# Moving one weight ring by 64 bytes within its 128-byte grid

**Profile.** How to read it: one execution, slowest core, us unless ns; L and a number is a source line. 1 busy time by engine, 2 the same in 40 slices (tenths; PEclk the granted TensorE clock), 3 DMA queues, 4 the chain that set the end, 5 groups by cost and what they waited for, 6 DMA issues and landing times. The chain is left out here.

```text
span 1919.0 us, 26969 instructions
## 1 busy us (share of the span) xinstructions
PE 1880.6 (98%) x10366; PEld 1583.1 (82%) x10366; DVE 786.4 (41%) x1395; ACT 731.9 (38%) x1201; POOL 959.1 (50%) x552
## 2 busy tenths in 40 slices
PE   7999999999999999999999999999999999999998
PEld 4998888888888878978578888888886988876998
DVE  5666543544344235545744101010146871227223
ACT  4324324422221245455846222222254332458235
POOL 2535653555554445475533555554353444557652
PEclk9999999999999999999999999999999999999999
DMA  9555543566656422225522333333232344321232
GB/s 353 163 169 163 169 157 103 180 183 188 194 177 211 140 88 79 80 89 144 159 69 78 99 96 92 96 99 96 80 97 66 90 104 106 88 83 39 69 105 93
DMA packets 222678, 236.71 MB, mean 123 GB/s; under 512 B 15248, under 2 KB 182968, under 8 KB 222312
## 3 DMA queue, kind: packets, MB, share of 16 engines
q1 hardware_dynamic: 217744, 219.31, 37.6%
q10 hardware_dynamic: 4824, 15.88, 2.5%
HBM read 232.36 MB, written 2.79 MB: 123 GB/s over the span
## 5 line engine op out<-in xcount | busy, mean ns | idle before, releaser
L862 POOL TENSOR_TENSOR w_lo<-raw,w_hi 128x1024 fp32r<-128x1024 f32 (+1 forms) x296 | 722.1, 2452 | 493.7 <-ACT w_hi L855 478.8
L1600 PE MATMUL acc<-hh,w_hi 128*128 128x512 f32 (+1 forms) x1472 | 552.4, 375 | 8.8 <-POOL w_lo L862 4.5
L1600 PE MATMUL acc<-hh,w_lo 128*128 128x512 f32 (+1 forms) x1472 | 546.3, 371 | 0.0
L1600 PE MATMUL acc<-hl,w_hi 128*128 128x512 f32 (+1 forms) x1472 | 546.0, 371 | 0.0
L855 ACT ACTIVATE w_hi<-raw 128x1024 fp32r<-128x1024 f32 (+1 forms) x292 | 304.2, 1052 | 404.2 <-DMA raw<-in_ffn_w_down 156.5
L1600 PEld LDWEIGHTS acc<-hh,w_hi 128*128 128x128 f32 x1472 | 277.4, 188 | 66.6 <-issue 16.6
L1600 PEld LDWEIGHTS acc<-hh,w_lo 128*128 128x128 f32 x1472 | 277.4, 188 | 48.2
L1600 PEld LDWEIGHTS acc<-hl,w_hi 128*128 128x128 f32 x1472 | 277.6, 189 | 46.0 <-issue 0.2
L2190 DVE SCALAR_TENSOR_TENSOR ada_wide<-ada_raw,c_act,ada_wide 128x1024 f32<-128x1024 f32 x84 | 153.6, 1829 | 147.0 <-DMA ada_raw<-in_ada_w 116.8
L1600 PE MATMUL acc<-w_hi,hh 128*128 128x256 f32 x672 | 192.0, 286 | 0.0
L1600 PE MATMUL acc<-w_hi,hl 128*128 128x256 f32 x672 | 190.3, 283 | 0.0
(11 more groups left out here) (564 smaller groups left out, 2816.4 us busy)
## 6 DMA issues: line engine op xcount, KB each, us to landing
raw<-in_ffn_w_gu SPq DMA_DIRECT2D x176, 256.0 KB, 3.2
raw<-in_w_in SPq DMA_DIRECT2D x52, 512.0 KB, 3.6
ada_raw<-in_ada_w SPq DMA_DIRECT2D x50, 512.0 KB, 6.3
raw<-in_ffn_w_down SPq DMA_DIRECT2D x44, 512.0 KB, 3.6
raw<-in_a_w_in SPq DMA_DIRECT2D x32, 512.0 KB, 3.6
ada_raw<-in_ada_w ACTq DMA_DIRECT2D x30, 512.0 KB, 5.3
raw<-in_a_w_out SPq DMA_DIRECT2D x16, 512.0 KB, 3.6
ada_raw<-in_kv_ada_w SPq DMA_DIRECT2D x16, 512.0 KB, 5.4
```

What stands on the lines that cost most here:

```text
L862: eng.tensor_tensor(w_lo[:, s, part, :], raw[:, s, part, :], w_hi[:, s, part, :].bitcast(F32), ALU.subtract).then_inc(w_split, 1)
L1600: ins = pe.matmul(out, w, x, start=first and n == 0, stop=last and n == len(pairs) - 1, skip_group_check=check)
```

**Old kernel.**

| what | value |
| --- | --- |
| median of three runs | 1922.01 us (1920.7 to 1923.54) |
| the profiled execution | 1920.68 us, span 1919.0 us |
| TensorE matmul (PE) busy | 1880.6 us, 98% |
| TensorE weight load (PEld) busy | 1583.1 us, 82% |
| VectorE (DVE) busy | 786.4 us, 41% |
| ScalarE (ACT) busy | 731.9 us, 38% |
| GpSimd (POOL) busy | 959.1 us, 50% |
| DMA | 236.71 MB, mean 123 GB/s |

**Computes.**

```python
def swiglu(h, w_gu, w_down):
    gu = h @ w_gu
    g, u = jnp.split(gu, 2, axis=-1)
    return (jax.nn.silu(g) * u) @ w_down

def gmlp_mixer(h, w_in, b_in, ln_g, ln_b, w_s, b_s, w_out):
    z = jax.nn.gelu(h @ w_in + b_in)
    u, v = jnp.split(z, 2, axis=-1)
    ...
    return y @ w_out

def fox_mixer(h, w_qg, q_norm_g, w_o, k, v, dcum):
    qg = h @ w_qg
    ...
    return (o * gate) @ w_o

def second_block(x, p, w_in, b_gate, conv_w, w_out, ...):
    ...
    proj = u @ w_in[i]
    ...
    h = h + jnp.concatenate([hm, ha], axis=-1) @ w_out[i]
    h = h + (p[i] @ w_ple[i]) * jax.nn.sigmoid(h @ w_ple_gate[i])
```

**Patch.**

`w_hi` starts 64 bytes behind a multiple of 128 instead of at one. The cursor then goes on at 128 bytes past its former place, so every tile behind the ring moves by exactly 128 bytes. `raw` and `w_lo` stay where they are. No instruction changes.

```diff
         raw = place("raw", [P, RING, KU, COLS])
         w_lo = place("w_lo", [P, RING, KU, COLS], F32R, at=ring_at)
-        w_hi = place("w_hi", [P, RING, KU, COLS], F32R)
+        w_hi = place("w_hi", [P, RING, KU, COLS], F32R, at=ring_at + 4 * RING * K + 64)
+        cursor[0] = ring_at + 8 * RING * K + P
         x_tok = place("x_tok", [P, NB, D])
```

**Effect.** The edit cost 0.8% of the run time.

The changed kernel takes 1937.69 us (median of 4 runs, 1935.34 to 1937.92) against 1922.78 us for the kernel before, measured beside it. The ratio is 1.008, with a 95% interval of 1.0066 to 1.0094: slower by 15 us, outside the forecast range. The profiled execution has a span of 1936.0 us, 17.0 us longer than before; it differs by more than the medians do because the one profiled before, at 1920.68 us, was the quickest of its four.

A forecast was written before the change was run, and what follows sets the result against it. The prediction took the kernel as bound by TensorE, busy 98% of the span; 0 us removed, 0 us added and about 0 ns per product gave 1922 us, with a range of 1914 to 1933 us.

The forecast's parts named there:

- TensorE bounds the kernel: Whole kernel: TensorE is busy 98% of the span, at a clock granted in full.
- only the pace of its products or a new wait can move the end: TensorE: with no instruction added, removed or resized, only its products' pace or a new wait before them affects the end.
- about 0 ns per product: TensorE's products: the changed phase adds about 0 ns to each, leaving the kernel at 1922 us.
- the rows show no sign that memory does: TensorE's weight products: high and low parts take equal times, 389 ns at 512 columns and 283 ns at 256.
- phase, within 128 bytes, of one operand: Weight products: this changes in two of every three, besides the phase of what ScalarE writes and GpSimd reads.
- 4,640 counted in three families: Products with a high part: 2,320 twice over; one nanosecond more or less on each is 4.6 us, 0.24%.
- The strongest rival: TensorE's high-part reads starting mid-128 bytes cost some 2.5 ns each, 11.6 us, ending about 1934 us; chance of slower 0.25.
- a mirror case: Weights and activations: the shifted phase relieves a collision, giving a few microseconds back; chance of faster 0.19.
- the feeders have room: ScalarE and GpSimd: 1058 and 2468 ns per full weight unit, 3.5 us together, against TensorE's 9.3 us.
- 24 products of 389 ns: TensorE's work on a full weight unit, taken as 9.3 us.

**Why the prediction was wrong.**

The main cause of the 15 us: the change moved both weight rings against the activations modulo 256 bytes, the high ring to an address 64 and the low ring to one 128 bytes lower, and products of 512 columns then start 232 ns apart (median) where activations stream, instead of 227 ns. Over all matmul starts these products account for 16.2 us, the 512-column products with streaming weights for 3.8 us more, and 256-column products give back 3.5 us; with all other starts the sum is 17.1 us, and the span grew by 17.0 us. It took no misaligned tile: with the high ring and all tiles behind it moved by 128 bytes, every tile keeping its place against the multiples of 128, the kernel took 1937.35 us, and with the same move by 256 bytes 1922.6 us. The pad of 128 bytes is enough for 14 of the 15 us; that the high ring stands at byte 64 added nothing clear of noise.

Point by point:

- That TensorE bounds the kernel and that only the pace of its products or a new wait can move the end was right. PE's busy time grew by 16.5 us beside the span's 17.0, and its waits for `w_lo` into `acc` went only from 4.5 to 4.7 us.
- The step that failed was the term "about 0 ns per product". It rested on "the rows show no sign that memory does", because products with the high and the low part took the same 389 ns. Equal times at one common phase say nothing of another phase. The prediction said so itself and gave slower a chance of 0.25, but the term stayed at zero. It measured +4.4 ns for each of the 3672 products with streaming activations of 512 columns, +2.3 ns for each of the 1632 with streaming weights of 512 columns, and -1.3 ns for each of the 2783 of 256 columns with streaming weights (the changes 16.2, 3.8 and -3.5 us divided by the counts).
- The frame was too small in two ways. It took "phase, within 128 bytes, of one operand" as all that changed, after the words of the change. The runs show a period of 256 (a move by 128 costs 14 us, one by 256 nothing), so the cursor's 128 bytes, which looked like nothing, put the low ring at its half. And it looked for the cost only in the two products in three that use the high part, with 4,640 counted in three families, of which its rows show two. The product of `hh` with the low ring slowed as well, from a mean of 390 to 395 ns; the step behind it grew by 4.0 ns, those behind the two products with the high ring by 4.5 and 4.7 ns.
- The strongest rival named was 2.5 ns more for each product that reads the high part. Its direction was right, and its time, 1934 us, was 4 us short; the range ended at 1933 us. That it came so near is luck, since its mechanism, a read that starts in the middle of 128 bytes, is wrong. With every tile moved by 64 bytes the kernel took 1924.03 us, a ratio of 0.9998 (0.9988 to 1.0008).
- That a mirror case could give time back was right for 256-column products. With both rings at addresses 64 bytes below those of the activations, modulo 256, the median of these steps fell from 120 to 114 ns and they gave back 13.7 us of the 14.9 us that the 512-column products lost; the kernel took 1925.25 us.
- That the feeders have room was right: 1058 ns on ScalarE as before and 2475 ns on GpSimd against 2468 ns, with hardly more waiting of TensorE for them. The room was overstated, though: 24 products of 389 ns were taken as 9.3 us for a slot of weights, but products overlap and start 227 ns apart, so a slot lasts 5.4 us, still more than the 3.5 us that the feeders need.

What stays open is the mechanism below this. Work on other engines and transfers is ruled out, since the step is as long where none of them runs (227 ns before, 231 ns after). The records show a weight load starting 3 ns after the product before it and lasting 188 ns of that product's 227, so by the records the two operands are read at the same time, and a conflict that depends on how the two addresses stand to each other would fit both the period and the sign. No run took the loads away, so this is argued and not shown. The Trainium skill, page "TensorE: Matmul & The Clock Gate", section "Step-by-step: what each phase is for", says that loading the next tile's weights does not steal read bandwidth from the running matmul, since there are two ports. Taken to mean that the two reads do not disturb each other at all, it would leave the time at 1922 us wherever the tiles lie. The steps of 227 against 232 ns do not agree with that reading, but no run here shows whether it is the two reads that disturb each other. Nor do the runs give a rule for the size. The high ring alone 64 bytes up against all else, modulo 256, cost 23 us, and both rings together 64 bytes up 14 us; the high ring alone 64 bytes down, where the change has it, was not run. And moving `hl` alone slowed products that do not read it, those of `hh` with the low ring from a mean of 390 to 394 ns.

**What to carry to other kernels.**

Where TensorE is the bound and each product loads new weights, as in these float32r streams, count the start addresses of the streamed and the stationary operand against each other modulo 256 bytes. A harmless-looking pad of 128 bytes cost 14 us of 1922 here, and in this kernel a difference of 0 was best for 512-column products and another one for 256-column products: moving only four stationary tiles of 256-column products by 64 bytes gave 1919.38 us against 1922.34 us. Since the runs give no rule for the size, a layout has to be measured. When a total stays put after a change of layout, sum the steps from start to start by the shape of product before calling it no effect; 15 us lost and 14 us gained stood behind one such total.

**What the runs showed of the hardware that was not expected.**

- The pace of float32r products depends on streamed minus stationary address modulo 256. It is not the only thing: off 0 the steps of one kind fall on levels some 3 to 6 ns apart, and equal addresses gave different shares of them in two kernels. Median steps, with all operands of a kind at one difference:

```
difference (bytes)        512 columns   256 columns, weights stream
0 (also 256)                 227 ns            120 ns
+64                          229 ns            118 ns
-64                          233 ns            114 ns
128                          232 ns            119 ns
+32 / -32                    234 / 234 ns      - / 117 ns
+96 / -96                    232 / 234 ns      - / 118 ns
```

- A difference of 0 is the best seen for 512 columns and the worst seen for 256 columns. At 0 the 256 further columns cost 107 ns (227 less 120), or 0.42 ns a column, which is one cycle of the 2.4 GHz level. By that estimate 512 and 256 columns are 213 and 107 ns, and at 0 both steps carry between 13 and 14 ns on top; elsewhere the longer product carries up to 21 ns and the shorter as little as 7.
- At 0 the steps are uniform (the middle eight tenths of 1216 steps behind `hl,w_hi` lie between 226 and 228 ns). In the changed kernel the same steps spread from 229 to 238 ns, and with the high ring and the rest moved by 128 the three products of a group step at fixed medians of 227, 232 and 234 ns. The last step of the three is the longest although the operands read in it, `hh` streaming and `w_hi` being loaded, are at a difference of 0. With `hl` alone moved, too, neighbours were slowed (the step behind `hh,w_hi` from 227 to 233 ns); a product's step depends on those around it.
- ScalarE writing and GpSimd reading the moved ring took practically the same time in both kernels: 1058 ns in both, and 2468 and 2475 ns.
